# A two-layer diffusion trunk: the first head's convolution in two parts, and running sums of squares and gate outputs in PSUM

## The edit

The first head's convolution is made in two parts. Once the context product is done, ScalarE copies context and half 0 to `rec` and makes the first 769 positions of `u` (`CUT`), between the roundings of tiles 5 and 6 of half 1; VectorE adds the taps there. The other 513 positions follow when half 1 is done. The first two gates' products are split in the same way. GpSimd clears the zero columns earlier and makes three of its low parts behind that. In the out map's norms, the running square sums lie in a PSUM bank between the first addition and the last, and the even tiles' gate outputs go to a PSUM bank, one bank for all, from which they are added to `X`. A semaphore for a copied sum and one for the zero columns are joined with others. The core of the diff:

```diff
+        CUT = LAT + HF - 1
@@ first_context
-                    product("A", k * P, [(context, Hc_hi[:, k], Hc_lo[:, k])], k == 0, k == KT - 1)
+                    mm = product("A", k * P, [(context, Hc_hi[:, k], Hc_lo[:, k])], k == 0, k == KT - 1)
+                mm.then_inc(left_rec, 1)
@@ head on TensorE
-                pe.wait_ge(u_made, hd + 1)
-                for gi in range(4):
+                if isinstance(hd, int) and hd == 0:
+                    pe.wait_ge(left_u, 5)
+                    for gi in range(2):
+                        if gi == 1:
+                            pe.wait_ge(ada_added, 1)
+                        b = 3 * gi
+                        for out, src in ((ps[:, b, 0:NC_], u[:, 0:NC_]), (ps[:, b + 1, 0:HF - 1], u[:, LAT:CUT])):
+                            pe.matmul(out, gw[:, gi], src, start=True, stop=True)
+                    pe.wait_ge(rec_evac, 1)
+                    pe.wait_ge(u_made, 1)
+                    for gi in range(2):
+                        b = 3 * gi
+                        for out, src in ((ps[:, b + 1, HF - 1:HF], u[:, CUT:CUT + 1]), (ps[:, b + 2], u[:, CUT + 1:TA])):
+                            mm = pe.matmul(out, gw[:, gi], src, start=True, stop=True)
+                        mm.then_inc(gate_done, 1)
+                    rest = (2, 3)
+                else:
+                    pe.wait_ge(u_made, hd + 1)
+                    rest = range(4)
+                for gi in rest:
@@ ScalarE, before the first head
-            fill_h(0, 0, 0, 1)
+            fill_h(0, 0, 0, 1, range(6))
+            act.wait_ge(left_rec, 1)
+            act.wait_ge(memset_done, 4)
+            A(rec[:, 2:2 + NC_], ps[:, 0, 0:NC_], ACT.Copy)
+            A(rec[:, 2 + LAT:2 + LAT + HF], ps[:, 1], ACT.Copy).then_inc(left_u, 1)
+            act.wait_ge(left_u, 1)
+            A(u[:, 0:CUT], rec[:, 0:CUT], ACT.Identity, scale=col("rg_conv_w"), bias=col("rg_conv_b"))\
+                .then_inc(left_u, 1)
+            fill_h(0, 0, 0, 1, (6, 7))
@@ GpSimd
-            lo_of_odd(0, 1)
+            lo_of_odd(0, 1, (1,))
...
-            ms.then_inc(zeros_ready, 1)
+            ms.then_inc(memset_done, 1)
+            lo_of_odd(0, 1, (3, 5, 7))
@@ VectorE: running sums, gates, taps
-            def chain_sums(q, h, ps_):
+            def chain_sums(q, h, ps_, bank=None):
+                total = square_cols(q, h, 0)
+                part = total if bank is None else ps[:, bank]
...
-                    to = square_cols(q, h, 0)
-                    TT(to, to, square_cols(q, h, p), ALU.add).then_inc(sum_even[h], 1)
+                    TT(total if p == chain_end(q, h) - 1 else part, total if p == 1 else part,
+                       square_cols(q, h, p), ALU.add).then_inc(sum_even[h], 1)
-            def gate(i, q, h, m):
+            def gate(i, q, h, m, bank=None):
...
-                STT(Y[:, m, hs(h)], Y[:, m, hs(h)], cG[:, i, m:m + 1], ps[:, rb_bank(q, h)],
-                    ALU.mult, ALU.mult).then_inc(y_scaled, 1)
+                if bank is not None and m % 2 == 0 and m:
+                    dve.wait_ge(x_new[0], 8 * i + 4 * h + m // 2)
+                STT(Y[:, m, hs(h)] if m % 2 or bank is None else ps[:, bank], Y[:, m, hs(h)], cG[:, i, m:m + 1],
+                    ps[:, rb_bank(q, h)], ALU.mult, ALU.mult).then_inc(y_scaled, 1)
@@ add_even
-                TT(X[:, m, hs(h)], X[:, m, hs(h)], Y[:, m, hs(h)], ALU.add).then_inc(x_new[0], 1)
+                TT(X[:, m, hs(h)], X[:, m, hs(h)], Y[:, m, hs(h)] if bank is None else ps[:, bank], ALU.add)\
+                    .then_inc(x_new[0], 1)
+            def convolve_left():
+                for tap in range(1, 4):
+                    dve.wait_ge(left_u, tap + 1)
+                    STT(u[:, 0:CUT], rec[:, tap:tap + CUT], col("rg_conv_w", tap * NH), u[:, 0:CUT], ALU.mult, ALU.add)\
+                        .then_inc(left_u, 1)
@@ VectorE, the out map
-            gate_tiles(0, 1, 0, range(KT))
-            chain_sums(2, 0, range(1, KT))
-            chain_sums(1, 1, range(1, 4))
+            dve.wait_ge(y_evac, KT)
+            gate_tiles(0, 1, 0, range(KT), 5)
+            dve.wait_ge(x_new[0], KT // 2)
+            chain_sums(2, 0, range(1, KT), 5)
+            dve.wait_ge(sum_even[0], evens_to(3, 0))
+            chain_sums(1, 1, range(1, 4), 5)
...
-            gate_tiles(0, 1, 1, range(KT))
-            chain_sums(2, 1, range(1, chain_end(2, 1)))
+            gate_tiles(0, 1, 1, range(KT), 1)
+            chain_sums(2, 1, range(1, chain_end(2, 1)), 3)
```

More of the change, by code:

```diff
@@ L341, in build_trunk @@
         gw_full, gate_done, gate_evac = sem("gw_full"), sem("gate_done"), sem("gate_evac")
-        memset_done, zeros_ready = sem("memset_done"), sem("zeros_ready")
+        memset_done = sem("memset_done")
         silu_done, softplus_step, lam_ready = sem("silu_done"), sem("softplus_step"), sem("lam_ready")
@@ L350, in build_trunk @@
         sum_both, sum_last = ([sem(f"{n}{h}") for h in range(2)] for n in ("sum_both", "sum_last"))
-        acc_done, acc_copied = sem("acc_done"), sem("acc_copied")
+        acc_done = sem("acc_done")
         ssq_done, rms_made = ([sem(f"{n}{h}") for h in range(2)] for n in ("ssq_done", "rms_made"))
@@ L362, in build_trunk @@
         rec_evac, conv_step, u_made = sem("rec_evac"), sem("conv_step"), sem("u_made")
+        left_rec, left_u = sem("first_rec_left"), sem("first_u_left")
         g_made, tanh_made, exp_made, sqrt_made = sem("g_made"), sem("tanh_made"), sem("exp_made"), sem("sqrt_made")
@@ L859, in square_sums @@
                 else:
-                    pe.wait_ge(acc_copied, 1)
+                    pe.wait_ge(acc_done, KT + 1)
                     column_sums(q, h, *total, True, True)
@@ L1455, in head @@
                 act.wait_ge(unit_done["A"], hd + 1)
-                if not first:
+                if first:
+                    A(rec[:, 3 + CUT:2 + TA], ps[:, 2], ACT.Copy).then_inc(rec_evac, 1)
+                else:
                     act.wait_ge(u_made, hd)
-                A(rec[:, 2:2 + NC_], ps[:, 0, 0:NC_], ACT.Copy)
-                A(rec[:, 2 + LAT:2 + TA], flat(ps[:, 1:3, :]), ACT.Copy).then_inc(rec_evac, 1)
+                    A(rec[:, 2:2 + NC_], ps[:, 0, 0:NC_], ACT.Copy)
+                    A(rec[:, 2 + LAT:2 + TA], flat(ps[:, 1:3, :]), ACT.Copy).then_inc(rec_evac, 1)
                 act.wait_ge(rec_evac, hd + 1)
@@ L1463, in head @@
                     act.wait_ge(iu_made, 2 * hd)
-                A(u[:], rec[:, 0:TA], ACT.Identity, scale=col("rg_conv_w", hd), bias=col("rg_conv_b", hd))\
+                at = CUT if first else 0
+                A(u[:, at:TA], rec[:, at:TA], ACT.Identity, scale=col("rg_conv_w", hd), bias=col("rg_conv_b", hd))\
                     .then_inc(conv_step, 1)
@@ L1511, in _ @@
             act.wait_ge(lam_ready, 1)
-            act.wait_ge(zeros_ready, 1)
+            act.wait_ge(memset_done, 4)
             head(0)
@@ L1836, in _ @@
             act.wait_ge(acc_done, KT)
-            A(square_cols(4, 0, 0), ps[:, 5], ACT.Copy).then_inc(acc_copied, 1)
+            A(square_cols(4, 0, 0), ps[:, 5], ACT.Copy).then_inc(acc_done, 1)
             norm_root(4, 0)
@@ L2343, in scale_tiles, with add_even @@
                             ALU.add, ALU.subtract).then_inc(h_ready[0], 1)
-            def gate(i, q, h, m):
+            def gate(i, q, h, m, bank=None):
                 dve.wait_ge(rb_done[h], q + 1)
-                STT(Y[:, m, hs(h)], Y[:, m, hs(h)], cG[:, i, m:m + 1], ps[:, rb_bank(q, h)],
-                    ALU.mult, ALU.mult).then_inc(y_scaled, 1)
-            def add_even(i, h, m):
+                if bank is not None and m % 2 == 0 and m:
+                    dve.wait_ge(x_new[0], 8 * i + 4 * h + m // 2)
+                STT(Y[:, m, hs(h)] if m % 2 or bank is None else ps[:, bank], Y[:, m, hs(h)], cG[:, i, m:m + 1],
+                    ps[:, rb_bank(q, h)], ALU.mult, ALU.mult).then_inc(y_scaled, 1)
+            def add_even(i, h, m, bank=None):
                 if i == 0 and h == 0:
@@ L2357, in add_even, with gate_tiles @@
                 dve.wait_ge(y_scaled, 16 * i + 8 * h + m + 1)
-                TT(X[:, m, hs(h)], X[:, m, hs(h)], Y[:, m, hs(h)], ALU.add).then_inc(x_new[0], 1)
-            def gate_tiles(i, q, h, ms):
+                TT(X[:, m, hs(h)], X[:, m, hs(h)], Y[:, m, hs(h)] if bank is None else ps[:, bank], ALU.add)\
+                    .then_inc(x_new[0], 1)
+            def gate_tiles(i, q, h, ms, bank=None):
                 for m in ms:
-                    gate(i, q, h, m)
+                    gate(i, q, h, m, bank)
                     if m % 2:
-                        add_even(i, h, m - 1)
+                        add_even(i, h, m - 1, bank)
             dve.wait_ge(softplus_step, 2)
@@ L2454, in _ @@
             scale_tiles(0, 0, 1, Y)
+            def convolve_left():
[3 more added lines that the diff above has]
+                        .then_inc(left_u, 1)
             def convolve(hd):
```

(17 more changed lines are left out.)

## The program it belongs to

```python
def branches(h):                                   # in the recurrent mixer, for context and for latent tokens
    z = h @ w_in
    g, rec = z[..., :D_RNN], z[..., D_RNN:]
    u = _dwconv(rec, conv_w, conv_b, (2, 1))       # 4 taps over positions, per channel
    return jax.nn.gelu(g), u
# per direction d and head: two gates, each a 128x128 product with u
r = sigmoid(u_head @ wa[d] + ba[d]);  i = sigmoid(u_head @ wx[d] + bx[d])
a = exp(-RG_C * r * softplus(-lam));  b = sqrt(1 - a * a) * (i * u)
y_lat += _linear_scan(a, b, h_final, rev)          # both directions
y = (g_lat * y_lat) @ w_out                        # the out map
x = x + g_m * _rms_norm(y, norm_post_mix)          # gate, then the running x
h = _modulate(_rms_norm(x, norm_pre_ffn), shift, scale)   # into the feed-forward part
```

## Baseline

| what | value |
|---|---|
| median of 3 runs | 2025.87 us (2022.21 to 2026.87) |
| profiled execution's own time | 2026.28 us |
| its span in the trace | 2024.5 us |
| TensorE (PE) busy | 1958.8 us, 97% |
| VectorE (DVE) busy | 1679.4 us, 83% |
| GpSimd (POOL) busy | 1271.4 us, 63% |
| ScalarE (ACT) busy | 997.7 us, 49% |
| granted TensorE clock, mean | 0.976 |

### Its profile

One profiled execution on the slowest core, in us unless ns is written; L12 is line 12 of the kernel. 1 busy time (PEld: TensorE's weight loads), 2 busy tenths in 40 slices (PEclk: granted clock), 3 DMA queues, 4 the chain that ended last, 5 costly groups with the idle time before them and its releaser, 6 DMA issues. The chain is left out here.

```text
span 2024.5 us, 27889 instructions
## 1 busy us (share of the span) xinstructions
PE 1958.8 (97%) x8762; PEld 1589.4 (79%) x8762; DVE 1679.4 (83%) x1778; ACT 997.7 (49%) x1423; POOL 1271.4 (63%) x846
## 2 busy tenths in 40 slices
PE   7899999999999999999999989999999999999997
PEld 3677777777888888888888768878888888888886
DVE  5588888887888899999988884787898888888888
ACT  5676758555544444445444545573334343343433
POOL 4434234565867888988778853456666555556665
PEclk9999999998999999999999989899999999999998
DMA  8232322532222322222222320211111111111114
GB/s 323 70 118 83 119 78 89 198 125 73 81 76 93 97 89 93 81 85 93 93 93 89 124 109 11 94 52 49 56 52 52 52 62 62 41 62 52 55 60 166
DMA packets 78016, 179.74 MB, mean 89 GB/s; under 512 B 5104, under 2 KB 28944, under 8 KB 77328
## 3 DMA queue, kind: packets, MB, share of 16 engines
q1 hardware_dynamic: 77968, 179.13, 25.9%
HBM read 166.52 MB, written 12.58 MB: 88 GB/s over the span
## 5 line engine op out<-in xcount | busy, mean ns | idle before, releaser
L2817 DVE TENSOR_TENSOR Y<-Y,ps 128x1024 f32<-128x1024 f32 x280 | 324.1, 1207 | 3.2
L2131 POOL TENSOR_TENSOR So_lo<-So_raw,So_hi 128x512 fp32r<-128x512 f32 x120 | 199.1, 1666 | 199.5 <-DVE So_raw L2753 170.3
L1697 ACT ACTIVATE So_hi<-So_raw 128x512 fp32r<-128x512 f32 x180 | 112.4, 625 | 148.5 <-POOL So_raw L2123 74.7
L1929 POOL TENSOR_TENSOR red<-red,E_quad 128x512 f32<-128x512 f32 x77 | 124.9, 1622 | 65.0 <-ACT E_quad L1743 62.2
L1882 POOL TENSOR_TENSOR WA_lo<-rawA,WA_hi 128x1024 fp32r<-128x1024 f32 x20 | 57.6, 2881 | 168.3 <-DVE u L2461 112.7
L1697 ACT ACTIVATE WB_hi<-rawB 128x512 fp32r<-128x512 f32 x120 | 74.7, 629 | 165.0 <-PE ps L1149 111.6
L1697 ACT ACTIVATE WA_hi<-rawA 128x512 fp32r<-128x512 f32 x120 | 73.1, 625 | 119.9 <-PE ps L1169 83.3
L1149 PE MATMUL ps<-T_hi,So_hi 128*128 128x512 f32 x336 | 131.3, 391 | 0.0
L1149 PE MATMUL ps<-T_hi,So_lo 128*128 128x512 f32 x336 | 130.8, 389 | 0.0
L1149 PE MATMUL ps<-T_lo,So_hi 128*128 128x512 f32 x336 | 130.7, 389 | 0.0
L1149 PE MATMUL ps<-H_hi,WA_hi 128*128 128x512 f32 x336 | 130.7, 389 | 0.0
(11 more groups left out here) (423 smaller groups left out, 6338.6 us busy)
## 6 DMA issues: line engine op xcount, KB each, us to landing
rawA<-wA SPq DMA_DIRECT2D x62, 512.0 KB, 3.2
rawB<-wB SPq DMA_DIRECT2D x62, 512.0 KB, 3.3
E_quad<-ada SPq DMA_DIRECT2D x44, 512.0 KB, 3.4
quad<-ada SPq DMA_DIRECT2D x8, 2048.0 KB, 9.3
rawB<-wC SPq DMA_DIRECT2D x22, 512.0 KB, 3.8
rawA<-wC SPq DMA_DIRECT2D x20, 512.0 KB, 3.7
ada_first<-ada SPq DMA_DIRECT2D x8, 1024.0 KB, 14.8
outT<-X SPq DMA_DIRECT2D x16, 512.0 KB, 4.4
```

What stands on the lines that cost most here:

```text
L1697: A(dst[:, at:at + HF], op_source(name), ACT.Copy).then_inc(op_hi, 1)
L1929: TT(red[:], red[:], E_quad[:, :, k % 2 * P:k % 2 * P + P], ALU.add).then_inc(red_made, 1)
L2131: TT(lo[:, at:at + HF], op_source(name), hi[:, at:at + HF].bitcast(F32), ALU.subtract)\
L2817: TT(at, at, ps[:, bank:bank + 2, :], ALU.add).then_inc(d_added, 1)
```

## Forecast, written ahead of the run

TensorE was taken to bound the kernel at both places, apart from two waits. 6 us (first head) + 4.8 (out map) + 0.5 (second half), about 11 us, gave 2015 us, range 2010 to 2021.

## Timing with the edit

The edit saved 0.56% of the run time.

The kernel after takes 2014.47 us (median of 5 runs, 2009.1 to 2017.44) against 2025.76 us before (5 runs, 2022.21 to 2026.87). The ratio is 0.9944, with a 95% interval of 0.9933 to 0.9955: 11.3 us less, between 9.1 and 13.6.

What follows compares the result with a forecast made beforehand.

Steps and rivals of the forecast that it cites:

- The first head's term, 6 us: First head: splitting the convolution removes TensorE's idle time and the slow gate, 7.5 us, less about 1 and 0.4 us.
- the idle time and the slow first gate: First head: 5.81 us of TensorE idle before the gate products, and about 1.7 us of low clock in the first gate.
- a new wait: First head: TensorE waits for the gates' evacuation, about 1 us taken off the gain.
- four more products: First head: four extra matmuls, 0.4 us taken off the gain.
- The out map's mechanism: Out map: sums in PSUM stay short beside GpSimd, the last ends about 5 us earlier, TensorE's 3.28 us wait goes.
- its term for the second half: Out map, second half: may give another 0.5 us.
- 3.3 us and about 1.5 us of clock: Out map: gain from TensorE's wait for the seventh sum going, 3.3 us, and about 1.5 us of clock.
- The strongest way to a loss, 2032 us: Inserted convolution work delays tiles 6 and 7, clock falls, single-buffered banks string gates and sums: 2032 us; slower had 0.07.

## Afterwards

### Why the prediction was right

The prediction was 2015 us, with a range of 2010 to 2021; 2014.47 us was measured. The main cause is that two waits of TensorE went, and with each the low clock behind it: the 5.81 us for the first head's convolution and the 3.28 us for the running square sums. Products that nobody reads, put into the two waits of the kernel before, brought the clock behind them back to 1.00 while the waits stayed as long, so it is the standstill that costs the clock. The split convolution alone takes 5.3 us off (ratio 0.9974, 0.9963 to 0.9985), the PSUM banks alone 8.5 us (0.9958, 0.9943 to 0.9974), the whole 11.3 us (0.9944, 0.9933 to 0.9955).

That the forecast and the median lie within a microsecond of each other is in part luck: the forecast summed up to 11.3 us, the stretches that changed gave 13.4 us in the traces, and the medians 11.3 us with an interval from 9.1 to 13.6.

**The first head's term, 6 us, held.** It was put together from the idle time and the slow first gate (7.5 us), less 1 us for a new wait and 0.4 us for four more products. The trace of after is 6.3 us shorter there (27.56 to 21.30 us). The new wait came at 0.49 us, not 1. The slow gate had been put at 1.7 us of low clock, and the clock was worth 1.4: in the kernel before with 24 useless products in the wait, the gates waited as long for the convolution, and the first one took 2.46 us at a granted clock of 1.00, in place of 3.83 us at 0.63. TensorE's busy time fell by 0.9 us, so that about 0.4 us is left for the four more products, an estimate from these two numbers. The two small misses point opposite ways and partly cancel.

**The out map's mechanism held, its term for the second half was too small.** The step was "3.3 us and about 1.5 us of clock", with half a microsecond more from the second half. The trace gained 7.1 us (74.43 to 67.32): 3.4 us up to the sums and 1.7 us in the stretch behind them, which went from a granted clock of 0.68 to 1.00. These 5.1 us are what the forecast had at 4.8. The stretch of the second half's norm gave another 1.6 us (6.16 to 4.57 us) where half a microsecond was allowed, and small pieces 0.4 us. TensorE did not stand still ahead of that stretch, so the list of waits does not show this gain; only the clock of the stretch does (0.73 before, 1.00 after).

**Sums, not gate outputs.** The forecast priced the sums and left the gates out, and the runs agree: the sums alone take 6.6 us of these 7.1 off the stretch, the gate outputs alone 2.5 us. The whole change without the gate outputs took 2012.08 us (ratio 0.9935, 0.9922 to 0.9949), no slower than with them. Both make the chain of sums end earlier, and once it ends before TensorE comes, ending earlier still is worth nothing. The gate outputs alone gave less although the wait of 3.28 us was gone with them too: their sums stayed at 1.67 us each, TensorE waited 0.90 and 0.80 us later on, and the stretch of the second half's norm kept its granted clock of 0.73.

**Why PSUM makes a sum shorter.** The forecast took from the trace of before, without a row for it, that operations which read PSUM stay short beside GpSimd. These are such rows, of GpSimd and VectorE:

```profile
403.89 2.44 POOL L1882 TENSOR_TENSOR WB_lo<-rawB,WB_hi 128x1024 fp32r<-128x1024 f32 x1 [5.27 <-ACT WB_hi L1325]
403.98 1.40 DVE L2348 SCALAR_TENSOR_TENSOR Y<-Y,cG,ps 128x512 f32<-128x512 f32 x2
405.29 1.59 DVE L2358 TENSOR_TENSOR X<-X,Y 128x512 f32<-128x512 f32 x1
```

Two gates that read PSUM take 1.40 us together beside GpSimd, and the single addition of two SBUF tiles behind them 1.59 us. In the trace of after a sum with one operand in PSUM takes 0.70 us while GpSimd works; the first of the chain, with both operands in SBUF, takes 1.87 us beside GpSimd and 0.70 us where GpSimd idles. That first sum writes to PSUM like the ones behind it, so it is the place of the inputs that counts, not that of the output. The Trainium skill, page "SBUF — State Buffer", section "Who interferes with whom", states this rule for the inputs, and the trace agrees by these numbers.

**What was feared did not come.** The strongest way to a loss, 2032 us, was that TensorE waits for tiles 6 and 7 of half 1 and that single PSUM banks string gates and sums together. The work set between the roundings of tiles 5 and 6 put off the end of tile 7's low part to 71.79 us, but TensorE began with tile 7 at 72.96 us, 1.2 us to spare. The single bank made VectorE wait at each even gate, but by some 0.2 us a time: a pair of gates with its addition took 2.1 us, against 1.9 us before where GpSimd was idle and 2.8 to 3.0 us where it was not.

**It reached the end.** TensorE was the limit from there on: between the first head and the out map both traces take the same time to 0.1 us, so nothing of the 6.3 us was given back there.

What is left open: the split convolution alone and the PSUM banks alone add up to 13.8 us by time, and the whole measured 11.3 us. The stretches that changed add up within 0.1 us, and the parts that did not change scatter by up to 6 us from one trace to the next, so no cause in the kernel has to be sought; that it is scatter alone is argued, not shown.

### What to carry to other kernels

A wait of TensorE can cost more than its length (here 1.4 us more behind 5.81 us, and 1.7 us more, with 1.6 us later on, behind 3.28 us): read the granted clock of the stretches behind it, and price what they get back at the high level too, those of the next small products included. A sum that VectorE keeps in PSUM reads one operand less from SBUF; where GpSimd works at the same time, that can halve it. Ask of each part whether the engine that waits still comes late after the other part is done: of two remedies for one wait the second may bring nothing.

### What the runs showed that was not expected

- The clock fell behind a wait a second time, without a second standstill: in the kernel before the stretch from 444.36 to 450.52 us, in which TensorE is busy throughout, had a granted clock of 0.73, 13 us after the stretch with 0.68. With the first wait filled by useless products both had 1.00. With only the gate outputs in PSUM the wait of 3.28 us was gone and the first stretch was at 1.00, but behind new waits of 0.90 and 0.80 us the second still had 0.73 over 6.21 us. So taking the long wait away is not enough for the second; how a wait leads to it, no run shows. The Trainium skill, page "TensorE: Matmul & The Clock Gate", section "HAM oscillation — how this bites in real kernels", tells of matmul work that is throttled again after each wait; the trace of before agrees for the first stretch (0.68 behind 3.28 us), while the second had no wait just before it.
- The same instructions from the feed-forward part's second half to the end took 1549.7 to 1556.0 us in the traces of the kernels here, all of which run the same products there. A single profile can so show a gain of 17.1 us where the medians differ by 11.3.
- The left taps took 4.04 us for three, 1.35 us each for 769 positions, where the right ones took 0.78 us each for 513, with GpSimd idle. The first and the third left tap took 1.02 us each and the second 1.93 us, while GpSimd made a low part from 70.28 to 71.79 us.
